# Activation pairs of PEER's dense stage loaded through four buffers instead of two, gate rows one pair earlier

## Chip, cores and metric

One Trainium2 chip, eight cores. Every core runs the same program on the whole sequence up to the last PEER block, where each core takes its own 64 tokens; no core waits for another. The metric is the device time of one execution in microseconds (us), taken on the slowest of the eight cores.

## What is computed

A two-layer decoder trunk over 512 tokens of width 1024: attention and a PEER block in layer 0, a recurrent block and a PEER block in layer 1, then a final RMSNorm. The change lies in the PEER block of layer 0, which retrieves single-neuron experts from a table of 128 x 128 = 16384:

```
# x: 512 tokens, ids/g: 8 heads x 16 picks for each token, u_tab, v_tab: 16384 x 1024
act = gelu(einsum('btd,bthkd->bthk', x, u_tab[ids]))
w   = g * act
out = einsum('bthk,bthkd->btd', w, v_tab[ids])
```

## The kernel before

**Two ways to the same sum.** The first 128 tokens are computed as written: POOL gathers one table row for each pick and token by indirect DMA (512 KB each for 128 tokens), and DVE forms the dot products and the weighted sums (class `Gather`; 24 of its 256 rows are used in the gate stage, the rest in the dense stage). The other 384 tokens (TD = 384) go through all 16384 experts: with a gate matrix G that is zero where nothing was picked, out = (gelu(x U) * G) V. The experts are cut into 128 slices of 128. Products are made from fp32r halves: each operand is split into a high part (ACT copies it) and a low part (the difference, on POOL or DVE), and TensorE adds three products.

**Three stages in order.** `peer_pick` picks the experts and, beside that, already makes the activations gelu(x U) of the first 46 slices; it stores them pair by pair in a DRAM tensor `acts` (named acts_ahead in the trace, 37 pairs of 384 KB). `peer_gates` builds the gate matrix, stores it in DRAM (`Gm`, gate_matrix in the trace), and makes the activations of 28 more slices; they pass through an SBUF tile `gate_acts` of two pair buffers (L1995 writes it, the store stands at L2031). `peer_dense` then walks the 128 slices: for slices 0 to 73 it loads ready activations, for 74 to 127 it makes them itself (function `U`).

**One slice in the dense stage.** For slice x: ACT copies the high part of v (v_hi, L2174), POOL subtracts for the low part (v_lo, L2213) and afterwards issues a gather (L1385, one for each slice from slice 4 to 73, about three from then on). DVE multiplies activation by gate into w (`weigh`, L2245), uses a gathered row (L1406 or L1414), and makes w_lo (L2251) once ACT has made w_hi (L2180). TensorE then runs 18 matmuls of 512 columns (`V`, L2148 to L2150). v_hi, v_lo, w, w_hi and w_lo have two buffers each, so ACT starts v_hi of slice x when the products of slice x - 2 are done. From slice 74 on a slice has 24 matmuls of 384 columns more (`U`).

**What SP issues, and when.** SP works on pairs q of two slices, in one queue in this order (L2106 to L2122): load v of pair q (1024 KB, L2110) once v_hi and v_lo of pair q - 2 are done; then, once w of pair q - 2 is done, for even q the gate rows of four slices (g, 768 KB, L2114) and the activations of pair q (`ahead`, 384 KB, L2119); then from q = 35 on u for the slices that the stage makes itself (1024 KB, L2103). v, g, u and `ahead` have two buffers each. DVE waits in `weigh(x)` for `ahead` of pair x // 2 and for g of x // 4.

Of the kernel before, what the change touches and what calls it, by code (L numbers as in the profile page):

```python
# [13 lines left out]
P = 128  # L14
# [27 lines left out]
NK = 128  # L42
# [4 lines left out]
AHEAD = 2 * GRP  # L47
# [1371 lines left out]
TD = SEQ - NG * P  # L1419
# [635 lines left out]
                sp.wait_ge(stored[i], 16 * ((STAGES + 1 - i) // 2))  # L2055


def peer_dense(c, name, hi, lo, A, Gm, acts, G, rows_used, acts_stored):


    nc = c.nc
# [5 lines left out]
    with ExitStack() as st:  # L2067
        def sb(n, shape, dt=F32):
            return st.enter_context(nc.sbuf_tensor(f"{name}_{n}", shape, dt))

        u, v = sb("u", [P, 2, 2, KD, P]), sb("v", [P, 2, 2, D])
        g = sb("g", [P, 2, STAGES, ROWS, STAGE])
        ahead = sb("ahead", [P, 2, 2, TD])
        a, w = sb("a", [P, 2, TD]), sb("w", [P, 2, TD])
        u_hi, u_lo = sb("u_hi", [P, 2, KD, P], F32R), sb("u_lo", [P, 2, KD, P], F32R)
        v_hi, v_lo = sb("v_hi", [P, 2, D], F32R), sb("v_lo", [P, 2, D], F32R)
        w_hi, w_lo = sb("w_hi", [P, 2, TD], F32R), sb("w_lo", [P, 2, TD], F32R)
        u_loaded, v_loaded, g_loaded, a_loaded = (
            [c.sem(f"{name}_{s}{i}") for i in range(2)] for s in ("u_loaded", "v_loaded", "g_loaded", "a_loaded"))
        block = st.enter_context(nc.Block())  # L2080
        v_rows = A["peer_v0"].rearrange("(j i) d -> i j d", i=NK)

# [12 lines left out]
        @block.sync  # L2095
        def _(sp):
            def load_u(q):

                if q >= 2:
                    sp.wait_ge(S["u_hi"], 2 * (q - 1))  # L2100
                    sp.wait_ge(S["u_lo"], 2 * (q - 1))
                j = AHEAD + 2 * q
                sp.dma_start(u[:, q % 2], A["peer_uT0"][j:j + 2].rearrange("j p k i -> p j k i")) \  # L2103
                    .then_inc(u_loaded[q % 2], 16)

            for q in range(NK // 2):  # L2106
                if q >= 2:
                    sp.wait_ge(S["v_hi"], 2 * (q - 1))
                    sp.wait_ge(S["v_lo"], 2 * (q - 1))
                sp.dma_start(v[:, q % 2], v_rows[:, 2 * q:2 * q + 2, :]).then_inc(v_loaded[q % 2], 16)  # L2110
                if q >= 2:
                    sp.wait_ge(S["w"], 2 * (q - 1))
                if q % 2 == 0:
                    sp.dma_start(g[:, q // 2 % 2], Gm[:, q // 2]).then_inc(g_loaded[q // 2 % 2], 16)  # L2114
                if 2 * q < AHEAD:
                    late = q - PICK_AHEAD // 2
                    if late >= 0:
                        sp.wait_ge(acts_stored[late % 2], 16 * (late // 2 + 1))
                    sp.dma_start(ahead[:, q % 2], acts[q]).then_inc(a_loaded[q % 2], 16)  # L2119

                if 0 <= 2 * q + 4 - AHEAD and q + 2 < NK // 2:
                    load_u(q + 2 - AHEAD // 2)  # L2122
# [105 lines left out]
        def _(dve):  # L2228
# [6 lines left out]
            def weigh(x):  # L2235
                if x >= AHEAD:
                    dve.wait_ge(S["gelu"], x - AHEAD + 1)
                    y = a[:, x % 2, :]
                else:
                    dve.wait_ge(a_loaded[x // 2 % 2], 16 * (x // 4 + 1))  # L2240
                    y = ahead[:, x // 2 % 2, x % 2, :]
                dve.wait_ge(g_loaded[x // 4 % 2], 16 * (x // 8 + 1))
                if x >= 2:
                    dve.wait_ge(S["w_lo"], x - 1)
                dve.tensor_tensor(w[:, x % 2, :].rearrange("p (s t) -> p s t", s=STAGES),  # L2245
                                  y.rearrange("p (s t) -> p s t", s=STAGES),
                                  g[:, x // 4 % 2, :, x % 4, :], ALU.mult).then_inc(S["w"], 1)
# [33 lines left out]
def peer(c, A):  # L2281
# [5 lines left out]
    with ExitStack() as st:  # L2287
        def sb(n, shape, dt=F32):
            return st.enter_context(nc.sbuf_tensor(f"{name}_{n}", shape, dt))
        hi, lo = sb("hn_hi", [P, KD, SEQ], F32R), sb("hn_lo", [P, KD, SEQ], F32R)  # L2290
        rows = sb("rows", [P, NG, D])
        ids, row_gates = sb("ids", [P, NG * PH * TOPK], U32), sb("row_gates", [P, NG * PH * TOPK])
        acts_stored = [c.sem(f"{name}_acts_stored{i}") for i in range(3)]
        picks, gates = ([sb(f"{n}{i}", [P, TD], F16) for i in range(2)] for n in ("picks", "gates"))
        iota = sb("iota", [P, NK, 2], F16)
        with ExitStack() as st3:
            W = PickInputs(c, name, st3, A)
            norm_block(c, f"{name}_norm", A["ffn_norm_g0"], hi, lo, W.first_loads, rows)
            peer_pick(c, f"{name}_pick", hi, lo, W, acts, acts_stored, picks, gates, iota, ids, row_gates)
        G = Gather(c, f"{name}_gather", st, PH * TOPK, A["peer_u0"], A["peer_v0"], rows, ids, row_gates, slots=9)  # L2300

        gate_acts = sb("gate_acts", [P, 2, 2, TD])
        gate_acts_stored = [c.sem(f"{name}_gate_acts_stored{i}") for i in range(2)]
        peer_gates(c, f"{name}_gate", hi, lo, A, acts, picks, gates, iota, Gm, G, ROWS_USED, gate_acts,
                   gate_acts_stored)
        peer_dense(c, f"{name}_dense", hi, lo, A, Gm, acts, G, ROWS_USED, gate_acts_stored)


def own_norm(c, name, g, gain_loaded, hn, hnT, loads=None):
# [424 lines left out]
```

## Time and profile before

| | us |
|---|---|
| median of 3 runs | 2319.5 (2309.69 to 2327.53) |
| the profiled execution's own time | 2321.43 |
| its span on the slowest core (4) | 2319.7 |
| spans of the eight cores | 2264.1 to 2319.7 |
| first and last `weigh` of a slice with loaded activations, core 4 | start at 1003.7 and 1361.8 |
| first and last `weigh` of a slice that the stage makes itself, core 4 | start at 1367.6 and 1833.1 |

Times in the trace count from the start of the span. Busy times of engines overlap: what counts is which wait ends last before TensorE's next matmul. A row of idle time names the one that released the engine.

### The profile page before, as it was taken

The page shows a single profiled execution, that of the slowest core. Times are in us where ns is not written, and L with a number is a line of the kernel's source. Part 1 is how long each engine was busy: PE and PEld are TensorE (multiplying, and loading weights), DVE is VectorE, ACT ScalarE, POOL GpSimd, SP SyncE. Part 2 cuts the span into 40 slices and gives each one's busy share as a digit, 9 for nine tenths or more (in the row PEclk, how much of TensorE's full clock was granted, in tenths as well). Part 3 has the DMA queues.
Part 4 walks back from the last instruction along what each step waited for, and adds up shares of the span by engine and source line. Part 5 has one row for each costly group of instructions (what it writes and reads, how often), then busy time and mean ns, then how long its engine had stood idle before and what let it go on. Part 6 is the DMA issues. An engine that isn't in the chain of part 4 may idle for free. (4 is left out here: it accounts for less than half of the span.)

```text
span 2319.7 us, 25722 instructions; the slowest of 8 cores (2264.1 to 2319.7 us)
## 1 busy us (share of the span) xinstructions
PE 1827.3 (79%) x9033; PEld 1515.4 (65%) x9033; DVE 1648.1 (71%) x2877; ACT 742.5 (32%) x1215; POOL 1212.5 (52%) x761
## 2 busy tenths in 40 slices
PE   5898998799999888969899999999999868560000
PEld 4686555689999888857677778888888755330000
DVE  3433455418999498838888878988888789519778
ACT  4133454333333234423333333333333336210000
POOL 2333533254445310057888858877887345206873
PEclk9876899899998778989999999999999989885555
DMA  4221001244434599978899989999999352438996
GB/s 111 64 65 36 1 1 51 59 141 137 137 109 126 187 274 291 281 264 287 301 313 303 310 272 320 337 328 329 330 328 320 128 151 64 147 134 256 326 327 267
DMA packets 249279, 476.36 MB, mean 205 GB/s; under 512 B 33472, under 2 KB 144576, under 8 KB 249152
## 3 DMA queue, kind: packets, MB, share of 16 engines
q1 hardware_dynamic: 193712, 272.85, 38.0%
q0 software_dynamic: 55440, 201.88, 26.2%
q8 instruction: 73, 1.20, 0.2%
q14 instruction: 54, 0.44, 0.1%
HBM read 432.34 MB, written 42.07 MB: 205 GB/s over the span
## 5 line engine op out<-in xcount | busy, mean ns | idle before, releaser
L2213 POOL TENSOR_TENSOR peer_dense_v_lo<-peer_dense_v,peer_dense_v_hi 128x1024 fp32r<-128x1024 f32 x128 | 340.7, 2662 | 238.7 <-ACT peer_dense_v_hi L2174 238.2
L2148 PE MATMUL bank<-peer_dense_v_hi,peer_dense_w_hi 128*128 128x512 f32 x768 | 310.7, 405 | 69.6 <-DVE peer_dense_w_lo L2251 65.0
L2149 PE MATMUL bank<-peer_dense_v_lo,peer_dense_w_hi 128*128 128x512 f32 x768 | 304.3, 396 | 0.0
L2150 PE MATMUL bank<-peer_dense_v_hi,peer_dense_w_lo 128*128 128x512 f32 x768 | 304.1, 396 | 0.0
L1385 POOL DMA_INDIRECT peer_gather_ring<-in_peer_u,peer_ids x128 | 163.6, 1278 | 135.3 <-DVE peer_gather_dots L1406 96.1
L2148 PEld LDWEIGHTS bank<-peer_dense_v_hi,peer_dense_w_hi 128*128 128x128 f32 x768 | 146.6, 191 | 127.4 <-issue 73.1
L2174 ACT ACTIVATE peer_dense_v_hi<-peer_dense_v 128x1024 fp32r<-128x1024 f32 x128 | 135.6, 1059 | 287.8 <-PE bank L2150 269.0
L1414 DVE SCALAR_TENSOR_TENSOR peer_gather_acc<-peer_gather_ring,peer_gather_w,peer_gather_acc 128x1024 f32<-128x1024 f32 x126 | 194.7, 1566 | 28.9 <-DMA peer_gather_ring<-in_peer_v,peer_ids 26.2
L1406 DVE CUSTOM_DVE_ANT_0 peer_gather_ring<-peer_gather_ring,peer_rows 128x1024 f32<-128x1024 f32 x128 | 182.7, 1442 | 22.3 <-DMA peer_gather_ring<-in_peer_u,peer_ids 22.3
L1585 PE MATMUL bank<-peer_hn_hi,peer_pick_w_hi 128*128 128x384 f32 (+1 forms) x496 | 179.2, 361 | 11.4 <-POOL peer_pick_w_lo L1691 7.1
L2251 DVE TENSOR_TENSOR peer_dense_w_lo<-peer_dense_w,peer_dense_w_hi 128x384 fp32r<-128x384 f32 x128 | 165.5, 1293 | 26.4 <-ACT peer_dense_w_hi L2180 25.3
L1385 POOL DMA_INDIRECT peer_gather_ring<-in_peer_v,peer_ids x128 | 163.9, 1280 | 28.7 <-issue 20.9
L1587 PE MATMUL bank<-peer_hn_hi,peer_pick_w_lo 128*128 128x384 f32 (+1 forms) x496 | 177.6, 358 | 0.0
L1586 PE MATMUL bank<-peer_hn_lo,peer_pick_w_hi 128*128 128x384 f32 (+1 forms) x496 | 177.5, 358 | 0.0
L1691 POOL TENSOR_TENSOR peer_pick_w_lo<-peer_u,peer_pick_w_hi 128x1024 fp32r<-128x1024 f32 x46 | 113.6, 2471 | 106.2 <-ACT peer_pick_w_hi L1634 106.2
L2150 PEld LDWEIGHTS bank<-peer_dense_v_hi,peer_dense_w_lo 128*128 128x128 f32 x768 | 146.8, 191 | 32.2
L2149 PEld LDWEIGHTS bank<-peer_dense_v_lo,peer_dense_w_hi 128*128 128x128 f32 x768 | 146.8, 191 | 27.7
L2180 ACT ACTIVATE peer_dense_w_hi<-peer_dense_w 128x384 fp32r<-128x384 f32 x128 | 66.4, 519 | 250.0 <-DVE peer_dense_w L2245 249.9
L2137 PE MATMUL bank<-peer_hn_hi,peer_dense_u_lo 128*128 128x384 f32 x432 | 145.1, 336 | 0.0
L2135 PE MATMUL bank<-peer_hn_hi,peer_dense_u_hi 128*128 128x384 f32 x432 | 144.9, 335 | 0.0
L2136 PE MATMUL bank<-peer_hn_lo,peer_dense_u_hi 128*128 128x384 f32 x432 | 144.7, 335 | 0.0
L2245 DVE TENSOR_TENSOR peer_dense_w<-peer_dense_ahead,peer_dense_g 128x384 f32<-128x384 f32 x74 | 57.1, 772 | 78.0 <-DMA peer_dense_ahead<-acts_ahead 77.9
(445 smaller groups left out, 4568.2 us busy)
## 6 DMA issues: line engine op xcount, KB each, us to landing
peer_dense_v<-in_peer_v SPq DMA_DIRECT2D x64, 1024.0 KB, 9.3
peer_dense_u<-in_peer_uT SPq DMA_DIRECT2D x27, 1024.0 KB, 12.6
gate_matrix<-peer_gate_stage SPq DMA_DIRECT2D x12, 2048.0 KB, 17.0
peer_dense_g<-gate_matrix SPq DMA_DIRECT2D x32, 768.0 KB, 10.8
peer_u<-in_peer_uT SPq DMA_DIRECT2D x23, 1024.0 KB, 5.9
peer_gate_u<-in_peer_uT SPq DMA_DIRECT2D x14, 1024.0 KB, 8.9
peer_dense_ahead<-acts_ahead SPq DMA_DIRECT2D x37, 384.0 KB, 10.5
even_w_in<-in_even_w_in SPq DMA_DIRECT2D x22, 512.0 KB, 4.7
```

Of the source, the lines that this page charges most:

```text
L1385: pool.indirect_dma_start(self.ring[n % self.SLOTS], None, self.u_tab if side == "u" else self.v_tab, bass.IndirectOffsetOnAxis(ap=self.id ...
L1406: dve.tensor_tensor_reduce(row, row, self.rows[:, k // self.picks, :], 1.0, 0.0, ALU.mult, ALU.add, self.dots[:, k:k + 1]) \
L1414: dve.scalar_tensor_tensor(acc[:], row, w, acc[:], ALU.mult, ALU.add).then_inc(self.used, 1)
L1585: pe.matmul(o, wh, hi[:, k, tokens], start=(k == 0), stop=False)
L1586: pe.matmul(o, wh, lo[:, k, tokens], start=False, stop=False)
L1587: last = pe.matmul(o, wl, hi[:, k, tokens], start=False, stop=(k == KD - 1))
L2137: last = pe.matmul(o, ul, hi[:, k, tokens], start=False, stop=(k == KD - 1))
L2148: pe.matmul(o[:], wh, vh, start=(x == 0), stop=False)
L2149: pe.matmul(o[:], wh, vl, start=False, stop=False)
L2150: last = pe.matmul(o[:], wl, vh, start=False, stop=(x == NK - 1))
L2213: pool.tensor_tensor(v_lo[:, x % 2], v[:, x // 2 % 2, x % 2], v_hi[:, x % 2].bitcast(F32), ALU.subtract).then_inc(S["v_lo"], 1)
L2251: dve.tensor_tensor(w_lo[:, x % 2], w[:, x % 2], w_hi[:, x % 2].bitcast(F32), ALU.subtract).then_inc(S["w_lo"], 1)
```

## The change

`peer_dense` gets `gate_acts`, the gate stage's two pair buffers, and joins them with its own two to a ring of four (`ahead[q % 4]`), with four semaphores in place of two. SP's order changes as follows. Pair 0: v, g of rows 0, activations of pairs 0 and 1, then of pair 2 (this one goes into a buffer of the gate stage, so SP first waits until the stores of that buffer have landed). Pair 1: v, g of rows 1, activations of pair 3 (with the same wait for the other buffer). From then on, at pair q: v of pair q, for odd q the g of the four slices that begin with pair q + 1, and the activations of pair q + 2. The waits of the stores in the last activation loads of the old code fall away, since pairs 2 and 3 waited for all of them. The guards (w of pair q - 2 done before g and activations, v_lo of pair q - 2 done before v) stay. No engine but SP has another order; DVE's `weigh` reads another buffer and waits for another semaphore.

```diff
-        ahead = sb("ahead", [P, 2, 2, TD])
+        own_ahead = sb("ahead", [P, 2, 2, TD])
+        ahead = [own_ahead[:, 0], own_ahead[:, 1], gate_acts[:, 0], gate_acts[:, 1]]
+        AS = len(ahead)
...
+            def load_g(b):
+                sp.dma_start(g[:, b % 2], Gm[:, b]).then_inc(g_loaded[b % 2], 16)
+
+            def load_ahead(q):
+
+                if q < AHEAD // 2:
+                    if 2 <= q < AS:
+                        sp.wait_ge(acts_stored[q % 2], 16 * ((GATE_AHEAD // 2 + 1 - q % 2) // 2))
+                    sp.dma_start(ahead[q % AS], acts[q]).then_inc(a_loaded[q % AS], 16)
+
             for q in range(NK // 2):
                 if q >= 2:
                     sp.wait_ge(S["v_hi"], 2 * (q - 1))
                     sp.wait_ge(S["v_lo"], 2 * (q - 1))
                 sp.dma_start(v[:, q % 2], v_rows[:, 2 * q:2 * q + 2, :]).then_inc(v_loaded[q % 2], 16)
+                if q == 0:
+                    load_g(0)
+                    load_ahead(0)
+                    load_ahead(1)
                 if q >= 2:
                     sp.wait_ge(S["w"], 2 * (q - 1))
-                if q % 2 == 0:
-                    sp.dma_start(g[:, q // 2 % 2], Gm[:, q // 2]).then_inc(g_loaded[q // 2 % 2], 16)
-                if 2 * q < AHEAD:
-                    late = q - PICK_AHEAD // 2
-                    if late >= 0:
-                        sp.wait_ge(acts_stored[late % 2], 16 * (late // 2 + 1))
-                    sp.dma_start(ahead[:, q % 2], acts[q]).then_inc(a_loaded[q % 2], 16)
+                if q % 2 and 2 * q + 2 < NK:
+                    load_g((q + 1) // 2)
+                load_ahead(q + 2)
...
-                    dve.wait_ge(a_loaded[x // 2 % 2], 16 * (x // 4 + 1))
-                    y = ahead[:, x // 2 % 2, x % 2, :]
+                    dve.wait_ge(a_loaded[x // 2 % AS], 16 * (x // (2 * AS) + 1))
+                    y = ahead[x // 2 % AS][:, x % 2, :]
```

The start of SP's queue in the dense stage, before (peer_dense_ahead are the stage's own buffers, each activation row is one pair):

```order
 L2110 DMA peer_dense_v<-in_peer_v 128x2x1024
 L2114 DMA peer_dense_g<-gate_matrix 128x1536
 L2119 DMA peer_dense_ahead<-acts_ahead 128x768
 L2110 DMA peer_dense_v<-in_peer_v 128x2x1024
 L2119 DMA peer_dense_ahead<-acts_ahead 128x768
```

and after (peer_gate_acts are the two buffers shared with the gate stage):

```order
 L2123 DMA peer_dense_v<-in_peer_v 128x2x1024
 L2110 DMA peer_dense_g<-gate_matrix 128x1536
 L2117 DMA peer_dense_ahead<-acts_ahead 128x768 x2
 L2117 DMA peer_gate_acts<-acts_ahead 128x768
 L2123 DMA peer_dense_v<-in_peer_v 128x2x1024
 L2110 DMA peer_dense_g<-gate_matrix 128x1536
 L2117 DMA peer_gate_acts<-acts_ahead 128x768
```

Two more activation pairs stand ahead of the second v, and the second g has moved from pair 2 to pair 1.

SP's queue where the stage goes over to activations of its own, pairs 34 to 36 (peer_dense_u is the u of slices 74 and on), before:

```order
 L2110 DMA peer_dense_v<-in_peer_v 128x2x1024
 L2114 DMA peer_dense_g<-gate_matrix 128x1536
 L2119 DMA peer_dense_ahead<-acts_ahead 128x768
 L2110 DMA peer_dense_v<-in_peer_v 128x2x1024
 L2119 DMA peer_dense_ahead<-acts_ahead 128x768
 L2103 DMA peer_dense_u<-in_peer_uT 128x2x1024
 L2110 DMA peer_dense_v<-in_peer_v 128x2x1024
 L2114 DMA peer_dense_g<-gate_matrix 128x1536
 L2119 DMA peer_dense_ahead<-acts_ahead 128x768
 L2103 DMA peer_dense_u<-in_peer_uT 128x2x1024
```

and after, pairs 34 to 37:

```order
 L2123 DMA peer_dense_v<-in_peer_v 128x2x1024
 L2117 DMA peer_dense_ahead<-acts_ahead 128x768
 L2123 DMA peer_dense_v<-in_peer_v 128x2x1024
 L2110 DMA peer_dense_g<-gate_matrix 128x1536
 L2106 DMA peer_dense_u<-in_peer_uT 128x2x1024
 L2123 DMA peer_dense_v<-in_peer_v 128x2x1024
 L2106 DMA peer_dense_u<-in_peer_uT 128x2x1024
 L2123 DMA peer_dense_v<-in_peer_v 128x2x1024
 L2110 DMA peer_dense_g<-gate_matrix 128x1536
 L2106 DMA peer_dense_u<-in_peer_uT 128x2x1024
```

The last activations are issued two pairs earlier, and the g rows stand ahead of u and v of the pair after, in odd pairs instead of even ones.

## Rows read from the trace of the kernel before

**Rows 1.** Spans and granted clocks of the cores.
```profile
core 3: 2300.4 us, clock 0.889
core 4: 2319.7 us, clock 0.882
```

**Rows 2.** Busy time by stretch, core 4, dense stage.
```profile
core 4: us, PE busy (x) PEld busy (x) DVE busy (x) ACT busy (x) POOL busy (x), PEclk, DMA share, GB/s
1050.00:1100.00 50.00, 45.82 (x193) 35.20 (x192) 40.89 (x38) 16.36 (x23) 39.83 (x23) 1.00 0.88 288
...
1300.00:1350.00 50.00, 45.81 (x193) 35.00 (x192) 41.04 (x42) 16.23 (x21) 40.72 (x22) 1.00 0.95 314
1400.00:1450.00 50.00, 49.29 (x249) 44.47 (x248) 43.25 (x42) 17.38 (x24) 42.96 (x26) 1.00 0.98 324
...
1700.00:1750.00 50.00, 48.54 (x246) 43.80 (x244) 39.21 (x45) 15.86 (x22) 40.40 (x26) 1.00 0.99 330
```

**Rows 3.** Waits between 1070 and 1330 us: total, times, longest.
```profile
DVE peer_dense_w L2245 <- DMA peer_dense_ahead<-acts_ahead: 31.8, 15, 3.8
...
PE bank L2148 <- DVE peer_dense_w_lo L2251: 22.0, 18, 2.1
```

**Rows 4.** Timeline of SP's DMA issues at pair 24: start, length.
```profile
1226.92 0.38 SPq L2110 DMA_DIRECT2D peer_dense_v<-in_peer_v  x1
1227.36 0.46 SPq L2114 DMA_DIRECT2D peer_dense_g<-gate_matrix  x1
1227.87 0.42 SPq L2119 DMA_DIRECT2D peer_dense_ahead<-acts_ahead  x1
```

**Rows 5.** Timeline of DVE around the same pair.
```profile
1239.15 1.00 DVE L2245 TENSOR_TENSOR peer_dense_w<-peer_dense_ahead,peer_dense_g 128x384 f32<-128x384 f32 x1 [3.21 <-DMA peer_dense_ahead<-acts_ahead]
1240.07 1.27 DVE L1414 SCALAR_TENSOR_TENSOR peer_gather_acc<-peer_gather_ring,peer_gather_w,peer_gather_acc 128x1024 f32<-128x1024 f32 x1
...
1242.20 3.42 DVE L1414 SCALAR_TENSOR_TENSOR peer_gather_acc<-peer_gather_ring,peer_gather_w,peer_gather_acc 128x1024 f32<-128x1024 f32 x1
```

**Rows 6.** Timeline of ACT, v_hi of slices 47 to 51.
```profile
1231.84 1.06 ACT L2174 ACTIVATE peer_dense_v_hi<-peer_dense_v 128x1024 fp32r<-128x1024 f32 x1 [3.04 <-PE bank L2150]
...
1236.20 1.06 ACT L2174 ACTIVATE peer_dense_v_hi<-peer_dense_v 128x1024 fp32r<-128x1024 f32 x1 [2.89 <-PE bank L2150]
...
1240.61 1.04 ACT L2174 ACTIVATE peer_dense_v_hi<-peer_dense_v 128x1024 fp32r<-128x1024 f32 x1
...
1246.42 1.06 ACT L2174 ACTIVATE peer_dense_v_hi<-peer_dense_v 128x1024 fp32r<-128x1024 f32 x1 [3.58 <-PE bank L2150]
...
1250.68 1.06 ACT L2174 ACTIVATE peer_dense_v_hi<-peer_dense_v 128x1024 fp32r<-128x1024 f32 x1 [2.79 <-PE bank L2150]
```

**Rows 7.** DMA between 1070 and 1340 us: traffic, then KB each, us to landing.
```profile
DMA packets 22310, 82.93 MB, mean 307 GB/s; under 512 B 2064, under 2 KB 2064, under 8 KB 22295
...
peer_dense_v<-in_peer_v SPq DMA_DIRECT2D x29, 1024.0 KB, 7.5
peer_dense_g<-gate_matrix SPq DMA_DIRECT2D x15, 768.0 KB, 10.0
peer_dense_ahead<-acts_ahead SPq DMA_DIRECT2D x29, 384.0 KB, 10.3
```

**Rows 8.** Timeline of POOL around pair 24.
```profile
1237.34 2.39 POOL L2213 TENSOR_TENSOR peer_dense_v_lo<-peer_dense_v,peer_dense_v_hi 128x1024 fp32r<-128x1024 f32 x1 [0.57 <-ACT peer_dense_v_hi L2174]
```

**Rows 9.** Waits at the stage's start, 996 to 1045 us.
```profile
PE bank L2148 <- DVE peer_dense_w_lo L2251: 15.8, 2, 12.2
```

**Rows 10.** Waits where the stage goes over to its own activations, 1330 to 1365 us.
```profile
DVE peer_dense_w L2245 <- DMA peer_dense_ahead<-acts_ahead: 12.9, 3, 8.7
...
PE bank L2148 <- DVE peer_dense_w_lo L2251: 5.9, 3, 3.4
...
ACT peer_dense_v_hi L2174 <- DMA peer_dense_v<-in_peer_v: 5.2, 1, 5.2
...
ACT peer_dense_u_hi L2168 <- DMA peer_dense_u<-in_peer_uT: 1.3, 1, 1.3
```

More of the change, by code:

```diff
@@ L2055, in _, with peer_dense @@
                 sp.wait_ge(stored[i], 16 * ((STAGES + 1 - i) // 2))
-def peer_dense(c, name, hi, lo, A, Gm, acts, G, rows_used, acts_stored):
+def peer_dense(c, name, hi, lo, A, Gm, acts, G, rows_used, gate_acts, acts_stored):
     nc = c.nc
@@ L2077, in peer_dense @@
         w_hi, w_lo = sb("w_hi", [P, 2, TD], F32R), sb("w_lo", [P, 2, TD], F32R)
-        u_loaded, v_loaded, g_loaded, a_loaded = (
-            [c.sem(f"{name}_{s}{i}") for i in range(2)] for s in ("u_loaded", "v_loaded", "g_loaded", "a_loaded"))
+        u_loaded, v_loaded, g_loaded = (
+            [c.sem(f"{name}_{s}{i}") for i in range(2)] for s in ("u_loaded", "v_loaded", "g_loaded"))
+        a_loaded = [c.sem(f"{name}_a_loaded{i}") for i in range(AS)]
         block = st.enter_context(nc.Block())
@@ L2305, in peer @@
                    gate_acts_stored)
-        peer_dense(c, f"{name}_dense", hi, lo, A, Gm, acts, G, ROWS_USED, gate_acts_stored)
+        peer_dense(c, f"{name}_dense", hi, lo, A, Gm, acts, G, ROWS_USED, gate_acts, gate_acts_stored)
 def own_norm(c, name, g, gain_loaded, hn, hnT, loads=None):
```

## Prediction

> **What bounds the kernel now.** I read the spans of the cores first. Core 4 is the slowest with 2319.7 us, the next ones are about 19 us shorter [rows 1]; the execution took 2321.4 us, 1.7 more than that span and 1.9 more than the median of the runs, and I work on core 4. The change touches only SP's loads in the dense stage, so I went to the stretches of that stage next. They show two parts. While activations are loaded (six stretches from 1050 to 1350 us) TensorE is busy 44 to 47 of 50 us and the DMA engines have a share of 0.87 to 0.95 and 288 to 314 GB/s; once the stage makes its own (seven stretches from 1400 to 1750 us) TensorE is busy 44 to 49 and the DMA share is 0.98 to 1.00 with 318 to 337 GB/s, mean 329 [rows 2]. The reader is to see that the first part has a little room on both, and that the second has hardly any on the DMA engines.
>
> Then the table of waits for 1070 to 1330 us, the even part of the loaded stretch. DVE waits 15 times, 31.8 us in total, for an activation pair, and TensorE waits 18 times, 22.0 us in total, for w_lo, which hangs on it [rows 3]. The timelines of pair 24 show how. SP issues v, then g, then the activations, at 1226.92, 1227.36 and 1227.87 [rows 4]. DVE can go on only at 1239.15, after 3.21 us of idling, 11.3 us after that issue [rows 5]. Activations need 10.3 us to land, 10.0 for g before them and 7.5 for v [rows 7]: in one queue the last issued lands last. There are as many waits as g loads, 15 each [rows 3, 7]: it is the pairs with g whose activations are late. v_hi starts at 1231.84, 1236.20, 1240.61, 1246.42 and 1250.68 [rows 6]: slices of 4.36, 4.41, 5.81 and 4.26 us, so of each four slices (one g load) one is about 1.5 us long, the one behind the late pair, and the four take 18.84. Of the others, 4.3 is what TensorE and the chain v_hi, v_lo beside it give: four of them would be 17.2.
>
> **Part 1: the activations come two pairs earlier, g one pair earlier.** Number and size of the DMAs stay, and the engines do the same instructions. Issued at pair q - 2, an activation pair has two pairs' time, some 17 us, more than before, against a wait of at most 3.8 us here [rows 3], and g, issued two slices before, has 8.6 us more. Both waits of DVE go, I expect, wholly. What is late next is one of three. (a) TensorE: four slices at 4.3, 17.2 us. (b) The DMA engines: four slices need two v (2048 KB), one g (768), two activation pairs (768) and four gathers of 512, in all 5632 KB or 5.77 MB. In 18.84 us that is 306 GB/s, and the view of the DMA has 307 [rows 7]. In 17.2 us it would be 335, and the mean that the later stretches reach with a full DMA share is 329 [rows 2]: 17.5 us. (c) v itself: it is issued at 1226.92 and wanted at 1236.20 [rows 4, 6], 9.3 us, and takes 7.5 in the median [rows 7]. That leaves 1.8 us, and in a queue that is full nearly all the time there is always something in front of it.
>
> Ends for this term: at most the 22.0 us that TensorE waits for w_lo in this stretch [rows 3], at least nothing. 260 us are 13.8 groups of four slices; by (b) each gives back 18.84 - 17.5 = 1.3 us, in all 18. Of this I leave 3 us to (c), a late v here and there, and take 15.
>
> The row says 329 GB/s at a full share, and the later stretches stay there for 350 us [rows 2]. By the Trainium skill (HBM Reference, Specifications) two cores share a domain of about 716 GB/s, so each gets about 358; by that figure the four slices' 5.77 MB would take 16.1 us, the DMA would not bind at all, and the sum would be the upper end. The measured rate is lower than the page's, and I go by the rate; what the page's would give is the second rival.
>
> **Part 2: the start.** TensorE waits there for w_lo 15.8 us in two waits, 12.2 of them before slice 0 [rows 9]; for pair 0 the order is as it was (v, g, activations), so those stay. The other 3.6 us are what could come back. Against it, the second v now has two activation pairs (0.79 MB, 2.4 us at 329 GB/s) more in front, and SP waits for the gate stage's last stores before pairs 2 and 3; but TensorE is still at slices 0 and 1 then, and behind SP's wait stands only v of pair 1 and what follows. Ends: 3.6 gained to 2.4 lost; I take 1.5 gained.
>
> **Part 3: going over to own activations.** There DVE waits 12.9 us in three waits, the longest 8.7, and TensorE 5.9 for w_lo; but ACT also waits 5.2 us for v of the same pair [rows 10], which now has g (0.79 MB) in front of it and one activation pair (0.39 MB) less, 1.2 us later at 329 GB/s. So v takes over most of what the activations leave. Ends: 5.9 and a loss of 1.2; I take 3 gained.
>
> **Part 4: the slices with own activations.** Here only g moves, from even pairs to odd ones, in the same place of the queue: behind v and ahead of u. u waited for once, 1.3 us, at the changeover [rows 10], and the stretch's DMA rate is at its ceiling whichever the order. Nothing. If u had no slack at all, 13 loads of g in front would cost 2.4 us each, but they stand in front of one u in two already. What hides g is that SP issues u only when u_lo of the pair before is free.
>
> Sum: 15 + 1.5 + 3 = 19.5 us less than the execution's 2321.4: 2301.9. Against the median of the runs the same 19.5 would give 2300.0. I forecast 2301, 0.8% less; a measurement of this kernel tells a change of about 1%, here 23 us, from none. The ends are 22.0 + 3.6 + 5.9 = 31.5 less, 2290, and nothing or 2 to 4 us more, 2321 to 2325. Should another core become the slowest the gain is cut off at about 19 us too, since the next ones stand at 2300.4 [rows 1]; they have such waits themselves, so I do not count it.
>
> **Rival 1: a late v takes the place of the late activations.** For it: a slack of 1.8 us only [rows 4, 6, 7], a DMA share of 0.9 already [rows 2], and v late at the changeover [rows 10]. Against it: between 1070 and 1330 us no wait for v stands in the table of waits, and the activations that now stand behind v are never urgent. If the groups stay at 18.4 us and more, 13.8 x 0.4 is 6 us or less: 2315 to 2321.
>
> **Rival 2: the DMA is no limit and four slices take 17.2 us.** For it: the burst needed is only 2% over 329, and pairs without a late load already run at 4.3 us a slice [rows 6]. Then 13.8 x 1.6 = 22 us come back in the stretch, and with ends of 3 and 5 the time is 2291. Against it: that asks for 335 GB/s without a gap, the rate of the best stretches.
>
> **Rival 3, slower: DVE and POOL block each other more.** POOL's v_lo takes 2.39 us [rows 8]; DVE's gather instruction takes 1.27 us by itself and 3.42 where it falls on a v_lo [rows 5]. The slice of 5.81 is such a one: DVE, late, started the gather beside v_lo, and w_lo came after both. A DVE that nothing holds back starts at once and could meet POOL more often. Price: 5.8 against 4.3, so 1.5 us for each slice hit. Now one in four is hit; it decides against the change from more than one in four, and at one in two the 60 slices would cost 60 x 0.25 x 1.5 = 22 us more, 2343. Against it: the long slice follows a late load, and three slices in four run at 4.3 with DVE and POOL meeting in each, in a rhythm that keeps itself. The Trainium skill (SBUF — State Buffer, SBUF: two separate sides) says that the port pair that DVE and GpSimd share is an exclusive lock, held for a whole instruction, and that the other one blocks fully. The trace agrees: 3.42 is 1.27 and nearly the whole of a v_lo.
>
> **How the numbers follow.** Forecast with its own range of 2294 to 2312: 0.56. Rival 1: 0.15. Rival 2: 0.23. Rival 3: 0.06. Faster by over 1% is below 2296.3: most of rival 2 (0.19) and a quarter of the forecast (0.14), 0.33. Slower by over 1%: most of rival 3, 0.04. Within 1%: the rest, 0.63. The range takes in rival 2 with the spread of the runs below it and rival 1 up to 2320: 2285 to 2320.
>
> **What would show it.** In the profile after: no wait of DVE for activations from slice 2 on, and none for g; groups of four slices near 17.6 us; a DMA share of 0.96 to 0.99 and 320 to 330 GB/s between 1050 and 1340 us; landing of v longer than 7.5 us, that of the activations beyond 10.3 without anyone waiting; the slices from 74 on as long as before. Wrong would be: waits of ACT for v of more than 6 us in the even part (rival 1), long slices of 5.8 without any late load (rival 3), or a stretch that is shorter while the time is not, which would mean that the later part gives it back.

## The result, and the profile after

| | before | after |
|---|---|---|
| median, us (22 runs each) | 2323.0 | 2306.9 |
| ratio to before, 95% interval | | 0.9916 [0.9891, 0.994] |
| profiled execution, own time, us | 2321.43 | 2295.03 |
| its slowest core | core 4, 2319.7 | core 0, 2293.3 |
| slices 0 to 73 (first to last `weigh`), core 4 / mean of 8 cores | 358.1 / 353.7 | 337.0 / 334.8 |
| slices 74 to 127, mean of 8 cores | 463.0 | 461.8 |

The change makes the kernel 0.84% faster by the ratio, where 0.8% was forecast; two later measurements gave 0.4 and 0.6% (below). The medians lie 16 us apart, 0.7%: they take in the slow executions, in which the cores of one die ran at a lower clock, and the ratio does not. The cleanest measure is in the trace: the loaded stretch, from the start of the first to the start of the last `weigh` of slices 0 to 73. It is 18.9 us shorter in the mean of the cores, against 19.5 us forecast, and the slices behind it give nothing back (463.0 and 461.8).

The spans of the cores tell less than they seem to.

```profile
core 0: 2293.3 us, clock 0.879
...
core 4: 2269.9 us, clock 0.903
```

Core 4 is 49.8 us shorter than in [rows 1]; but it entered the dense stage at 973.0 where it had entered it at 1003.7. Of the 49.8, 30.7 are from ahead of the stage, which the change does not touch. Core 0 is as long as before (2294.0 there, 2293.3 here): its stage began at 999.4 where it had begun at 978.7, and its loaded stretch took 332.6 instead of 356.1. A single profiled pair of spans on one core can thus be off by more than the whole effect, and all comparisons below are of the stretch, over eight cores.

The `weigh` rows of core 4, grouped by form (count, min/median/max in ns, first and last start), with the idle time of DVE ahead of them:

```profile
L2258 DVE TENSOR_TENSOR peer_dense_w<-peer_dense_a,peer_dense_g x54: 542/548/2765, 1315.8 to 1775.9; 128x384 f32<-128x384 f32 x54
L2258 DVE TENSOR_TENSOR peer_dense_w<-peer_dense_ahead,peer_dense_g x38: 543/546/2748, 973.0 to 1310.0; 128x384 f32<-128x384 f32 x38
...
  DMA peer_dense_ahead<-acts_ahead: 19.1, 1
```

From 973.0 to 1310.0 are the 337.0 us of the table. One wait for activations is left, that before slice 0, where the order of the loads is as it was. Before, DVE waited 38 to 63 us in 18 to 25 waits on each core behind slice 0; of [rows 3]'s 31.8 us in 15 waits nothing is left, and no wait for g came in their place.

The waits of core 4 between 1040 and 1300 us, in total, times, longest:

```profile
ACT peer_dense_v_hi L2187 <- DMA peer_dense_v<-in_peer_v: 34.8, 9, 5.0
...
PE bank L2161 <- DVE peer_dense_w_lo L2264: 10.2, 13, 2.1
ACT peer_dense_u_hi L2181 <- DMA peer_dense_u<-in_peer_uT: 3.3, 1, 3.3
```

TensorE's wait for w_lo, 22.0 us in [rows 3], is down to 10.2. But at the top stands a wait that [rows 3] did not have: ACT waits nine times for v. Over the whole loaded stretch, slice 0 included, it was 7 to 21 us in 1 to 4 waits on each core; now it is 35 to 56 us in 8 to 14. Not all of it is lost: ACT idles about 2.8 us ahead of a v_hi in any case, for TensorE ([rows 6] has 2.79 to 3.58). Nine times 2.8 us is 25, so some 9.6 of the 34.8 us lie beyond that. The timelines of SP and ACT around one such v show how it comes about.

```profile
1173.40 0.61 SPq L2110 DMA_DIRECT2D peer_dense_g<-gate_matrix  x1
1174.06 0.43 SPq L2117 DMA_DIRECT2D peer_dense_ahead<-acts_ahead  x1
1181.79 0.38 SPq L2123 DMA_DIRECT2D peer_dense_v<-in_peer_v  x1
```

```profile
1186.74 1.06 ACT L2187 ACTIVATE peer_dense_v_hi<-peer_dense_v 128x1024 fp32r<-128x1024 f32 x1 [3.07 <-PE bank L2163]
...
1192.63 1.06 ACT L2187 ACTIVATE peer_dense_v_hi<-peer_dense_v 128x1024 fp32r<-128x1024 f32 x1 [4.42 <-DMA peer_dense_v<-in_peer_v]
1193.60 0.51 ACT L2193 ACTIVATE peer_dense_w_hi<-peer_dense_w 128x384 fp32r<-128x384 f32 x1
1195.38 1.06 ACT L2187 ACTIVATE peer_dense_v_hi<-peer_dense_v 128x1024 fp32r<-128x1024 f32 x1 [1.28 <-PE bank L2163]
```

The v that is late is the one behind a pair with g: g and an activation pair are issued at 1173.40 and 1174.06, v at 1181.79, and v_hi can start only at 1192.63, 10.8 us after that issue. It follows the v_hi before it by 5.89 us, and the next one follows by 2.75: part of the delay is made up at once. In [rows 4] a v stood behind the same bytes; there the late activations stopped all engines first, so nobody asked for it that early.

The view of the DMA of core 4 between 1040 and 1300 us (mean busy share in tenths, traffic, then KB each and us to landing):

```profile
DMA  9999999999987999988989999979999999799999
...
DMA packets 22347, 83.34 MB, mean 321 GB/s; under 512 B 2059, under 2 KB 2059, under 8 KB 22332
...
peer_dense_v<-in_peer_v SPq DMA_DIRECT2D x29, 1024.0 KB, 8.5
peer_dense_g<-gate_matrix SPq DMA_DIRECT2D x15, 768.0 KB, 10.7
...
peer_dense_ahead<-acts_ahead SPq DMA_DIRECT2D x13, 384.0 KB, 11.8
```

Against [rows 7] everything lands later, v by 1.0 us, g by 0.7, activations by 1.5, and the rate is 321 instead of 307 GB/s. Nobody waits for the last two any more. The windows of the same core, beside [rows 2]:

```profile
1020.00:1070.00 50.00, 48.78 (x205) 37.33 (x204) 46.76 (x40) 16.92 (x24) 41.16 (x24) 1.00 0.98 325
1220.00:1270.00 50.00, 48.04 (x202) 36.74 (x201) 47.08 (x39) 16.77 (x24) 40.71 (x23) 1.00 0.94 324
1370.00:1420.00 50.00, 50.00 (x255) 45.50 (x254) 44.57 (x53) 16.44 (x24) 43.62 (x26) 1.00 0.99 332
```

TensorE does 202 to 205 matmuls in 50 us of the loaded stretch where it did 193, at a granted clock of 1.00 (2.4 GHz) in both, and the DMA share has come up from 0.88 and 0.95 to 0.94 and 0.98. On the page, which shows core 0, TensorE's first row of this stage gives its idle time, with what ended most of it:

```profile
L2161 PE MATMUL bank<-peer_dense_v_hi,peer_dense_w_hi 128*128 128x512 f32 x768 | 309.0, 402 | 45.8 <-DVE peer_dense_w_lo L2264 39.6
```

The page of before, which shows core 4, has 69.6 us there, 65.0 of it for w_lo.

Where the stage goes over to its own activations (core 4, 1300 to 1335 us), beside [rows 10]:

```profile
ACT peer_dense_v_hi L2187 <- DMA peer_dense_v<-in_peer_v: 4.3, 1, 4.3
...
ACT peer_dense_u_hi L2181 <- DMA peer_dense_u<-in_peer_uT: 3.3, 1, 3.3
```

The 12.9 us in which DVE waited for activations are gone, but v and u are late instead. From slice 70 to 74 core 4 takes 25.6 us instead of 27.5; the mean of the cores is 24.0 instead of 24.3.

### The profile page after: what moved, and what is told of

Its sections match the earlier page's. It is cut to its first block and busy times, and to the rows that moved or that the text cites. A ratio compares the mean times of both kernels' runs of the same rounds, so it can differ in the third digit from the quotient of the medians.

```text
span 2293.3 us, 25715 instructions; the slowest of 8 cores (2255.6 to 2293.3 us)
## 1 busy us (share of the span) xinstructions
PE 1825.4 (80%) x9033; PEld 1513.1 (66%) x9033; DVE 1678.7 (73%) x2877; ACT 740.8 (32%) x1215; POOL 1203.8 (52%) x761
## 5 line engine op out<-in xcount | busy, mean ns | idle before, releaser
L2226 POOL TENSOR_TENSOR peer_dense_v_lo<-peer_dense_v,peer_dense_v_hi 128x1024 fp32r<-128x1024 f32 x128 | 333.5, 2606 | 223.0 <-ACT peer_dense_v_hi L2187 222.2
L2264 DVE TENSOR_TENSOR peer_dense_w_lo<-peer_dense_w,peer_dense_w_hi 128x384 fp32r<-128x384 f32 x128 | 224.2, 1751 | 44.2 <-ACT peer_dense_w_hi L2193 42.3
L2161 PEld LDWEIGHTS bank<-peer_dense_v_hi,peer_dense_w_hi 128*128 128x128 f32 x768 | 145.7, 190 | 103.2 <-issue 69.6
L1406 DVE CUSTOM_DVE_ANT_0 peer_gather_ring<-peer_gather_ring,peer_rows 128x1024 f32<-128x1024 f32 x128 | 187.6, 1482 | 19.9 <-DMA peer_gather_ring<-in_peer_u,peer_ids 19.9
L1414 DVE SCALAR_TENSOR_TENSOR peer_gather_acc<-peer_gather_ring,peer_gather_w,peer_gather_acc 128x1024 f32<-128x1024 f32 x126 | 186.4, 1508 | 19.3 <-DMA peer_gather_ring<-in_peer_v,peer_ids 15.8
L1385 POOL DMA_INDIRECT peer_gather_ring<-in_peer_v,peer_ids x128 | 158.2, 1236 | 28.7 <-issue 22.6
L516 POOL TENSOR_TENSOR proj_w_lo<-even_w_in,proj_w_hi 128x1024 fp32r<-128x1024 f32 (+1 forms) x23 | 54.6, 2378 | 101.4 <-ACT proj_w_hi L400 101.2
```

The source lines that it names most:

```text
L1385: pool.indirect_dma_start(self.ring[n % self.SLOTS], None, self.u_tab if side == "u" else self.v_tab, bass.IndirectOffsetOnAxis(ap=self.id ...
L1406: dve.tensor_tensor_reduce(row, row, self.rows[:, k // self.picks, :], 1.0, 0.0, ALU.mult, ALU.add, self.dots[:, k:k + 1]) \
L1414: dve.scalar_tensor_tensor(acc[:], row, w, acc[:], ALU.mult, ALU.add).then_inc(self.used, 1)
L2161: pe.matmul(o[:], wh, vh, start=(x == 0), stop=False)
L2226: pool.tensor_tensor(v_lo[:, x % 2], v[:, x // 2 % 2, x % 2], v_hi[:, x % 2].bitcast(F32), ALU.subtract).then_inc(S["v_lo"], 1)
L2264: dve.tensor_tensor(w_lo[:, x % 2], w[:, x % 2], w_hi[:, x % 2].bitcast(F32), ALU.subtract).then_inc(S["w_lo"], 1)
```

## Experiments

The questions were: which half of the change gives the gain (the ring of four buffers, or g a pair earlier); what bounds the loaded stretch now (the late v, the DMA rate, or DVE and POOL); and what a cure for the late v is worth. "Stretch" is always slices 0 to 73, mean of the eight cores. All kernels of one set were timed beside the kernel before. The first set held the first four experiments, the second the next four, the third the last four. The changed kernel itself was not in the first set. There its first measurement, 334.8, is used; slices 74 to 127 took 461.8 us in it and 460.8 to 463.3 in the first set, so the two ran at the same pace.

**The ring alone.** From the changed kernel, g goes back to where it was:

```diff
-                    load_g(0)
...
-                if q % 2 and 2 * q + 2 < NK:
-                    load_g((q + 1) // 2)
+                if q % 2 == 0:
+                    load_g(q // 2)
```

> The changed kernel with g issued in even pairs again, as before; only the ring of four and the early activations stay. Theory (a load is late by its place in SP's queue; g and activations both need the two slices' head start): DVE waits for no activations, but for g in the pairs with g, 1 to 2 us each, about 15 times; mean over the cores of the time from the first to the last weigh of a loaded slice between 340 and 348 us (before 353.7, changed 334.8); time 8 to 13 us below the kernel before. Rival (the activations were all that was late, g's move is decoration): 334 to 337 us, same time as the changed kernel, 16 to 20 us below before.

Measured: ratio 0.9928 [0.9893, 0.9963], stretch 340.1, at the edge of the theory's range. The time is 16.5 us below before by the medians, which is in the rival's range; but the interval reaches from 9 to 25 us, so only the stretch and the waits decide. The `weigh` rows of core 4 give the idle time of DVE ahead of them:

```profile
  DMA peer_dense_g<-gate_matrix: 38.4, 14
```

With the activations out of the way, DVE waits for g in the same pairs: 2.7 us a wait on core 4, more than the expectation had, and 37 to 43 us in 12 to 17 waits on each core. The stretch is still 13.6 us shorter than before. The likely reason, which is not tested by itself, is that g, issued ahead of the activations, lands earlier than they did.

**g a pair earlier, alone.** On the kernel before:

```diff
+                if q == 0:
+                    load_g(0)
...
-                if q % 2 == 0:
-                    sp.dma_start(g[:, q // 2 % 2], Gm[:, q // 2]).then_inc(g_loaded[q // 2 % 2], 16)
+                if q % 2 and 2 * q + 2 < NK:
+                    load_g((q + 1) // 2)
```

> The kernel before with only g moved to the odd pairs; two activation buffers, activations in their own pair. Theory: the late pair only changes from even to odd, DVE still waits about 15 times, 40 to 60 us in all; mean loaded stretch 350 to 356 us, time within 4 us of the kernel before. Rival (g's own lateness was a good part of the loss): 343 to 348 us and 6 to 10 us less.

Measured: ratio 0.9981 [0.9958, 1.0005], no difference clear of noise, stretch 355.2, which is 1.5 us more than before. The waits of core 4 between 1070 and 1310 us:

```profile
DVE peer_dense_w L2250 <- DMA peer_dense_ahead<-acts_ahead: 27.5, 14, 3.7
```

On all cores behind slice 0, 127 of the 173 waits are now for activations of odd pairs, where 128 of 174 were for those of even pairs; g in front of them is the same 768 KB. Alone this half does nothing; with the ring it adds the rest: 353.7 before, 340.1 with the ring, 334.8 with both.

**What the loads of activations cost now.** The changed kernel without the activation loads of pairs 4 to 36 (the four buffers keep pairs 0 to 3):

```diff
-                if q < AHEAD // 2:
+                if q < AS:
...
-                    dve.wait_ge(a_loaded[x // 2 % AS], 16 * (x // (2 * AS) + 1))
+                    dve.wait_ge(a_loaded[x // 2 % AS], 16)
```

> Leaves out the activation loads of pairs 4 to 36: slices 8 to 73 use the four pairs already in the buffers, so 384 KB less for each pair, 14% of the traffic. It asks what holds the changed kernel's loaded stretch at 334.8 us. Theory (v is late behind g and activations in a queue that is nearly full): late v mostly gone, ACT waits on v in the even part at most 3 times a core, loaded stretch 321 to 326 us. Rival (DVE and POOL blocking each other is what is left): stretch stays at 331 to 335 us, with long slices as now.

Measured (one profile, no timing): stretch 324.3, v waits 13 to 27 us in 3 to 7 on each core. On core 4 between 1020 and 1270 us:

```profile
ACT peer_dense_v_hi L2187 <- DMA peer_dense_v<-in_peer_v: 13.8, 4, 3.9
```

The rate falls to 284 GB/s there, and the stretch becomes 10.5 us shorter. So the activation loads cost the changed kernel about that, through v. The late v did not go as far as the theory had it: four waits in this part on core 4, where at most three were expected. Nor does the run separate the two ways in which a load can cost: its bytes, and its place in front of v. The next experiment keeps the bytes.

**v slice by slice.** The changed kernel, with v loaded in two halves of 512 KB, each issued when its own half of the buffer is free; four semaphores:

```diff
-                if q >= 2:
-                    sp.wait_ge(S["v_hi"], 2 * (q - 1))
-                    sp.wait_ge(S["v_lo"], 2 * (q - 1))
-                sp.dma_start(v[:, q % 2], v_rows[:, 2 * q:2 * q + 2, :]).then_inc(v_loaded[q % 2], 16)
+                for x in (2 * q, 2 * q + 1):
+                    if q >= 2:
+                        sp.wait_ge(S["v_hi"], x - 3)
+                        sp.wait_ge(S["v_lo"], x - 3)
+                    sp.dma_start(v[:, q % 2, x % 2], v_rows[:, x, :]).then_inc(v_loaded[x % 4], 16)
...
-                act.wait_ge(v_loaded[x // 2 % 2], 16 * (x // 4 + 1))
+                act.wait_ge(v_loaded[x % 4], 16 * (x // 4 + 1))
```

> The changed kernel with v loaded slice by slice (512 KB each), each as soon as its own half of the buffer is free, so the even slice's v is issued one slice (4.3 us) earlier; same bytes. Theory (v is late by its place in the queue, not by the rate): waits for v nearly gone in the loaded stretch, stretch 323 to 329 us, time 6 to 12 us below the changed kernel, 24 to 31 below before. Rival (the DMA rate of 329 GB/s is the limit): another load becomes late, stretch 332 to 335 us and no time won against the changed kernel.

Measured: ratio to before 0.987 [0.9841, 0.99], median 2292.1, stretch 326.7, slices 74 to 127 461.3. The waits of core 4 between 1020 and 1270 us, then its DMA in the same window:

```profile
ACT peer_dense_v_hi L2189 <- DMA peer_dense_v<-in_peer_v: 18.6, 6, 3.5
...
PE bank L2163 <- DVE peer_dense_w_lo L2266: 1.5, 5, 0.6
```

```profile
DMA  9999999999999999999999999999999999999999
...
DMA packets 22784, 83.00 MB, mean 332 GB/s; under 512 B 2535, under 2 KB 2535, under 8 KB 22769
...
peer_dense_v<-in_peer_v SPq DMA_DIRECT2D x57, 512.0 KB, 10.4
```

The same bytes, and each half takes longer to land than the whole did (10.4 against 8.5 us), but the first half goes out one slice earlier. No slice of the window is below a share of 0.9, where the changed kernel has 0.7 and 0.8 in several: as I read it, its queue ran low between two pairs while SP waited for a whole v buffer. TensorE's waits for w_lo all but vanish, and the stretch is 8.1 us shorter than the changed kernel's. The waits for v are not nearly gone, as the theory had it (six are left here), but they cost little.

**The same without activation loads.** v slice by slice together with the edit of the third experiment:

> v slice by slice and, as in the run without refills, the activation loads of pairs 4 to 36 left out (14% less traffic). It asks whether anything of the DMA is left in the 326.7 us of the loaded stretch with v by slice. Theory (the queue was the cause and is gone): nothing more comes back, 322 to 326 us. Rival (the rate still limits a little): 316 to 320 us.

Measured (one profile): stretch 321.2, 0.8 below the range of the theory and 1.2 above that of the rival, so something does come back. v waits are 4 to 11 us on each core, the rate on core 4 is 290 GB/s, and TensorE's wait for w_lo there is 0.2 us. With 42 GB/s less traffic than the fourth experiment the stretch is 5.5 us shorter. That compares two sets, though, and the second ran slower (slices 74 to 127 took 470.0 us here). Against the same kernel in the third set (332.9) the difference is 11.7 us. So the activation loads cost 5.5 to 11.7 us with v by slice; whether that is less than the 10.5 without it is not shown.

**v slice by slice on the kernel before.** The fourth experiment's edit, on before:

> The kernel before with v by slice alone. Theory (in before the activations are the late load, v is not): nothing is won, loaded stretch 350 to 357 us, time within 5 us of the kernel before. Rival (v by slice helps by itself, the ring is not needed for it): 343 us or less and 8 us or more won.

Measured: stretch 344.8, 5.2 below the theory's range and 1.8 above the rival's. I had held that before is bound by the late activations and would not care how v comes. Its times were too few and too far apart for a ratio, so the third set repeats it.

**No gathers in the loaded stretch.** The fourth experiment with the 232 gathered rows that the stage has left all moved behind slice 74:

```diff
-        ahead_rows = min(AHEAD - FIRST_ROWS, left_rows)
+        ahead_rows = 0
```

> v by slice, and the 70 gathered rows that the loaded stretch issues and uses moved behind slice 74 (all 232 rows between slices 74 and 123): no gather instruction of DVE beside v_lo, no descriptors made by POOL, 36% less traffic in the stretch. Theory (what is left there is DVE and POOL blocking each other round the gathers, since without activation traffic it stayed): loaded stretch 312 to 316 us, all slices at 4.3 us. Rival (the rest is the start of the stage and TensorE's own pace): 320 us or more. The part after slice 74 gets longer by 20 us or more in both, since its DMA is full already, so the whole is no faster.

Measured (one profile): stretch 316.4, or 4.33 us for each of 73 slices; slices 74 to 127 take 585.1 (the work is there now), and the time is 2393.8. The `weigh` rows of core 4 and its waits between 1020 and 1270 us:

```profile
L2260 DVE TENSOR_TENSOR peer_dense_w<-peer_dense_ahead,peer_dense_g x38: 544/546/559, 976.6 to 1292.9; 128x384 f32<-128x384 f32 x38
```

```profile
ACT peer_dense_v_hi L2189 <- PE bank L2165: 163.2, 58, 3.6
```

This is the floor that the runs reached. It lies 0.4 us above the theory's range and under the rival's. ACT waits for TensorE alone in this window, in 58 slices 163.2 us, 2.8 us each; at 216 GB/s no v is late, and no `weigh` takes more than 0.559 us (on core 4 of the other kernels the longest take 2.75 to 3.38). The fifth experiment, of the same set, has the gathers and no activation loads; here it is the other way round, and no activation load is waited for behind slice 0. So the 4.8 us between the two are about what the gathers cost where there is no activation traffic, their 512 KB each and their share in DVE and POOL together. Where both kinds of traffic are there, leaving the gathers out is worth more: 10.3 us against the fourth experiment and 16.5 against the same kernel in the third set, across sets both.

**The changed kernel once more.**

> The changed kernel once more, beside these: a ratio to the kernel before of 0.990 to 0.994, loaded stretch 333 to 337 us.

Measured: ratio 0.9959 [0.9929, 0.999], median 2312.3 against 2323.2, stretch 342.3: 7.5 us longer than in the first profile and outside what I expected. Slices 74 to 127 took 468.2 instead of 461.8. That part is near the full DMA share in every kernel, so this set looks like one with slower DMA; hence a last set with all four combinations side by side.

**Two by two in one set.** The kernel before and the changed one, each with v by pair and by slice.

> First of four kernels on one chip (with and without the change, v by pair and by slice), since the last call's chip gave the changed kernel 342 us in the loaded stretch where the first had 335. The kernel before: loaded stretch 350 to 360 us; ratio to itself 1 within 0.4%.

> The changed kernel on the same chip: 12 to 19 us less than f_before in the loaded stretch; less of them the slower this chip's DMA, as the late v takes more of it then.

> v by slice without the change. Theory (activations are the late load there): within 4 us of f_before. Rival (moving v forward takes its second half out of the way of g and activations, which then land sooner, so it wins by itself): 7 us or more less than f_before, as 344.8 us on the last chip hints.

> Change and v by slice: 7 to 14 us less than f_after in the loaded stretch, 326 to 333 us; time 0.983 to 0.990 of the kernel before. If both parts cure different late loads their gains add up, to within 3 us; if they cure the same, this kernel is no better than the better of the two.

| | ratio, 95% | stretch | 74 to 127 | DVE for activations, each core | ACT for v, each core |
|---|---|---|---|---|---|
| before | 0.9991 [0.9963, 1.002] | 356.0 | 466.9 | 71 to 87 us in 19 to 26 | 11 to 22 us in 2 to 5 |
| changed | 0.994 [0.991, 0.997] | 342.2 | 467.0 | the first only | 50 to 74 us in 11 to 19 |
| before, v by slice | 0.9931 [0.9903, 0.9959] | 345.5 | 467.5 | 48 to 64 us in 18 to 21 | 4 to 7 us in 1 |
| changed, v by slice | 0.9873 [0.9842, 0.9904] | 332.9 | 466.3 | the first only | 26 to 45 us in 8 to 13 |

(The waits for activations take in the one before slice 0.) The change gives 13.8 us, v by slice gives 10.5 on before and 9.3 on the changed kernel, and both together give 23.1. My theory said at most 4 us on before; it fell, and the rival held. Core 4 between 1050 and 1290 us shows why, first of before:

```profile
DVE peer_dense_w L2245 <- DMA peer_dense_ahead<-acts_ahead: 34.9, 18, 3.5
```

```profile
peer_dense_v<-in_peer_v SPq DMA_DIRECT2D x25, 1024.0 KB, 7.3
peer_dense_ahead<-acts_ahead SPq DMA_DIRECT2D x26, 384.0 KB, 10.5
peer_dense_g<-gate_matrix SPq DMA_DIRECT2D x12, 768.0 KB, 10.1
```

and then of before with v by slice:

```profile
DVE peer_dense_w L2247 <- DMA peer_dense_ahead<-acts_ahead: 18.1, 12, 3.4
```

```profile
peer_dense_v<-in_peer_v SPq DMA_DIRECT2D x52, 512.0 KB, 6.5
peer_dense_ahead<-acts_ahead SPq DMA_DIRECT2D x26, 384.0 KB, 9.3
peer_dense_g<-gate_matrix SPq DMA_DIRECT2D x13, 768.0 KB, 8.3
```

The first half of v is issued a slice (4.3 us) earlier, so only the other half stands directly in front of g and the activations, and they land 1.8 and 1.2 us sooner. Late activations were late by v's bytes, too. On the changed kernel the same edit takes ACT's waits for v on core 4 from the first row to the second:

```profile
ACT peer_dense_v_hi L2187 <- DMA peer_dense_v<-in_peer_v: 35.9, 8, 5.7
```

```profile
ACT peer_dense_v_hi L2189 <- DMA peer_dense_v<-in_peer_v: 25.7, 7, 5.9
```

The change with v by slice is the best kernel of the study, 0.987 of before in two separate sets, where the changed kernel had 0.9916 in its first measurement, 0.9959 in the second set and 0.994 in the third.

## Why the prediction came out, point by point

**What bounds the kernel.** It held in the main. All waits of DVE for activations behind slice 0 went, on every core, and with them half of TensorE's wait for w_lo. One reading was too neat: that 15 waits and 15 g loads are the same pairs. Three of the 15 were at pairs without g (slices 14, 22 and 26), and over all cores 46 of 174. That the two halves are of unequal worth was not said in the prediction; the ring gives 13.6 us, g alone none, both 18.9.

**Part 1, the even part.** Forecast 15 us, measured 15.2 for slices 10 to 70 (284.7 to 269.4, from the starts of `weigh` on eight cores). The parts of that number are less good. A group of four slices took 18.98 us in the mean of the cores and takes 17.96, where 17.5 was worked out before 3 us were left for a late v. The DMA rate came to 321 GB/s over 1040 to 1300 us, not 329, at a share of 0.93 to 0.99, where 0.96 to 0.99 had been named as a sign. The 17.5 itself is what v by slice reaches, in the first set (262.2 us, 17.48 a group). So the term that was mis-sized is (c), the late v: the sign of its 3 us was right, but it cost 17.96 less 17.48, or 7.2 us in 15 groups. That the sum agrees is luck: the groups of before were longer than the one that was read (18.98, not 18.84), and there were 15 of them, not 13.8. In the third set the same part gave 9.9 us (285.4 to 275.5), well short of the 15.

**The rate and the rule beside it.** Stretches of 50 us with a DMA share of 0.98 and more have 308 to 344 GB/s on cores 0 and 4 of all these kernels, and the best loaded stretch has 332 over 250 us, with a share of 0.9 or more in every slice of it. The Trainium skill (HBM Reference, Specifications) gives a core about 358 GB/s; by that figure traffic would not have held the stretch back. No stretch reached it, and taking the activation loads away shortened the loaded stretch by 10.5 us. But loading v by slice shortened it by 8.1 us with every byte still there, so most of the 10.5 can be the place of v in the queue and not the rate. What the rate alone costs was not measured.

**Part 2, the start.** Forecast 1.5 us, measured 3.3 (slices 0 to 10, 50.5 to 47.2), close to the upper end of 3.6: the two extra activation pairs in front of the second v cost nothing that shows. In the third set it was 2.2.

**Part 3, the changeover: this step missed.** Forecast 3 us, measured 0.4 in the mean of the cores from slice 70 to 74, 1.9 on core 4, where the 3 had been read, and 1.7 in the mean of the third set. v was said to take over most of what the activations leave; v and u took over nearly all of it. The wait for u was missing from the sum: g in front of u was put at nothing, since SP issues u only when the buffer of an earlier pair is free, but the first two u have no u ahead of them to wait for, and the first now stands behind g. With the ring alone no core waits for u at the changeover, and the four slices take 22.2 us; with g a pair earlier five of the eight do, 1.0 to 3.9 us each, and they take 24.0.

**Part 4, own activations.** Forecast nothing, measured 463.0 and 461.8; and the four kernels of the third set lie within 1.2 us of each other.

**Rival 1, the late v.** By the letter of the test (more than 6 us of waits for v in the even part) this rival came true: 34.8 us. By its time, 2315 to 2321, it did not. The test was badly put, since a wait of ACT that replaces one of 2.8 us for TensorE costs only what lies beyond. The right reading is that it takes back part of the gain, 8 to 9 us of what was to be had. In the two later sets the late v took more: groups of four slices took 18.3 and 18.4 us, close to the bound that this rival had named (18.4), and the gain was 0.4 and 0.6%.

**Rival 2, four slices in 17.2 us.** It did not come with this change. The other experiments show where it lies. In groups of four slices (slices 10 to 70) they took 17.5 us with v by slice, 17.3 without activation loads and 17.1 with the gathers gone and a third less traffic (216 GB/s against 332).

**Rival 3, DVE and POOL.** What it says of DVE and POOL came true, its price did not. By itself a w_lo takes 0.55 us, as at 1241.26 in before (first row, core 4). Beside a v_lo it takes 2.59, as at 1237.82 in the changed kernel, and without gathers it takes 2.1 us and more in every slice of the window (last row: min/median/max in ns):

```profile
1241.26 0.55 DVE L2251 TENSOR_TENSOR peer_dense_w_lo<-peer_dense_w,peer_dense_w_hi 128x384 fp32r<-128x384 f32 x1
```

```profile
1237.46 2.54 POOL L2226 TENSOR_TENSOR peer_dense_v_lo<-peer_dense_v,peer_dense_v_hi 128x1024 fp32r<-128x1024 f32 x1 [0.55 <-ACT peer_dense_v_hi L2187]
1237.82 2.59 DVE L2264 TENSOR_TENSOR peer_dense_w_lo<-peer_dense_w,peer_dense_w_hi 128x384 fp32r<-128x384 f32 x1
```

```profile
L2266 DVE TENSOR_TENSOR peer_dense_w_lo<-peer_dense_w,peer_dense_w_hi x59: 2147/2442/2453, 1019.2 to 1267.8; 128x384 fp32r<-128x384 f32 x59
```

Over the loaded stretch 41.6 of 74 w_lo in the mean of the cores took more than 1.5 us before, 66.5 do now and 71 without gathers, each of them beside a v_lo. A DVE that nothing holds back does meet POOL more often. But slices over 5 us (from one v_hi to the next, slices 10 to 70) became rarer, 13 to 19 on a core before and 6 to 12 now, and without gathers TensorE never waits for w_lo in slices 10 to 70. So a w_lo of 2.4 us at the same place in every slice costs TensorE nothing there.

**What stays open.** The gain of the change was 0.84% in the first measurement, then 0.4 and 0.6%. The stretch of slices 74 to 127 was 461 to 463 us in the first measurement and the first set and 466 to 470 in the others, for every kernel that does the same work there, and ACT waited longer for v in the changed kernel where it was slower. A DMA that is a per cent slower would do both, but what differed between the sets was not found. The second set ran on another chip than the first; the third bears the chip number of the first and was slow all the same. Nor was the cost of the gathers split into their traffic and their hold on DVE and POOL.

## What to carry to other kernels

If one load in a queue is always late, give it a buffer more and issue it earlier, but then look at the load that stands behind it: in a stretch near the DMA rate the lateness moves on, and here 8 of 27 us of possible gain went that way, and 9 of 23 in the third set. Splitting the largest load so that its first half goes out as soon as half of its buffer is free helped whichever load was the late one (10.5 and 9.3 us), for no byte less. Judge such a change by the stretch between two named instructions over all cores, since stages ahead of it moved single cores by 20 to 30 us.

## What the runs showed of the hardware

- A load's time to land says more of the queue than of its size: the 512 KB half of v took 10.4 us in a queue that was full throughout (332 GB/s), 6.5 us in one with gaps (315 GB/s), and the whole of v, 1024 KB, 7.3 to 8.8 us (medians on core 4).
- The same loads in the same part of the program (slices 74 to 127) took 461 to 463 us in the first two series of runs and 466 to 470 in the two later ones, means of eight cores. These differences of up to 2% are 3 to 9 us, while the change itself was worth 9 to 20 us of the whole time.
- `weigh`, a product of 128x384 elements, takes 0.54 us on DVE, up to 3.38 in stretches with gathers, and never more than 0.559 in the one without (core 4), though POOL makes v_lo in both. w_lo, of the same size, is the one that meets v_lo there: 2.15 to 2.45 us in every slice of the window, against 0.54 by itself.
